# Turning the modulated rows inside the out projection, with the router product in two halves

**Profile.** How to read it: one execution, slowest core, us unless ns; L and a number is a source line. 1 busy time by engine, 2 the same in 40 slices (tenths; PEclk the granted TensorE clock), 3 DMA queues, 4 the chain that set the end, 5 groups by cost and what they waited for, 6 DMA issues and landing times.

```text
span 2140.8 us, 32065 instructions
## 1 busy us (share of the span) xinstructions
PE 1984.1 (93%) x9082; PEld 1498.8 (70%) x9082; DVE 1602.0 (75%) x2191; ACT 1298.0 (61%) x1931; POOL 467.9 (22%) x598
## 2 busy tenths in 40 slices
PE   5899998888999999999996899978999999999995
PEld 3545554466888888888873687366888888888872
DVE  1166664466999999999986443374999999999986
ACT  2213333125889888988881321123898888889871
POOL 2000001031333333333320000021333333333320
PEclk9999999989999999999998899978999999999998
DMA  9243544226999999999989331035999999999957
GB/s 339 82 177 133 213 187 148 95 92 241 371 383 386 388 378 370 375 370 371 377 308 337 95 89 30 7 134 197 364 365 370 390 392 399 376 383 383 374 212 277
DMA packets 185955, 586.53 MB, mean 274 GB/s; under 512 B 41166, under 2 KB 75006, under 8 KB 160689
## 3 DMA queue, kind: packets, MB, share of 16 engines
q1 hardware_dynamic: 145664, 529.52, 66.5%
q0 software_dynamic: 40240, 56.36, 7.3%
HBM read 597.18 MB, written 74.53 MB: 314 GB/s over the span
## 4 chain that ended last, share of the span: by engine, by line
PE 87%; DVE 7%; DMA 3%; ACT 2%; issue 1%; SPq 0%; DVEq 0%; POOLq 0%; ACTq 0%
PE pp L645 20%; PE pp L647 20%; PE pp L646 20%; PE pp L942 5%; PE pp L827 5%; PE pp L720 3%; PE pp L801 2%; PE pp L969 2%; PE pp L657 2%; PE pp L773 2%; PE pp L886 1%; PE pp L704 1%; DMA adax<-in_ada_w 1%; PE pp L794 1%; PE pp L926 1%
## 5 line engine op out<-in xcount | busy, mean ns | idle before, releaser
L1443 DVE TENSOR_TENSOR wl<-adaw,wh 128x1024 fp32r<-128x1024 f32 x520 | 613.4, 1220 | 47.8 <-ACT wh L1129 47.1
L1129 ACT ACTIVATE wh<-adaw 128x1024 fp32r<-128x1024 f32 x532 | 540.6, 1085 | 20.0 <-PE pp L647 19.6
L645 PE MATMUL pp<-wh,xTh 128*128 128x512 f32 x1040 | 420.3, 404 | 11.9 <-DVE xTl L1565 11.9
L646 PE MATMUL pp<-wl,xTh 128*128 128x512 f32 x1040 | 409.4, 394 | 0.0
L647 PE MATMUL pp<-wh,xTl 128*128 128x512 f32 x1040 | 408.6, 393 | 0.0
L1443 DVE TENSOR_TENSOR wl<-raw,wh 128x1024 fp32r<-128x1024 f32 x260 | 307.0, 1222 | 39.0 <-ACT wh L1129 38.8
L614 POOL DMA_INDIRECT rows_of_experts<-yo,yid x130 | 135.6, 1043 | 717.5 <-ACT yo L1181 706.4
L1129 ACT ACTIVATE wh<-raw 128x1024 fp32r<-128x1024 f32 x260 | 263.5, 1080 | 0.0
L645 PE MATMUL pp<-wh,hTh 128*128 128x512 f32 x552 | 229.2, 415 | 13.5 <-DVE hTl L1456 10.0
L645 PEld LDWEIGHTS pp<-wh,xTh 128*128 128x128 f32 x1040 | 198.6, 191 | 50.3 <-DVE xTl L1565 6.2
L647 PEld LDWEIGHTS pp<-wh,xTl 128*128 128x128 f32 x1040 | 197.2, 190 | 42.4
(11 more groups left out here) (295 smaller groups left out, 2682.4 us busy)
## 6 DMA issues: line engine op xcount, KB each, us to landing
adaw<-in_exp_w_gate SPq DMA_DIRECT2D x195, 512.0 KB, 5.4
adaw<-in_exp_w_up SPq DMA_DIRECT2D x195, 512.0 KB, 6.9
adaw<-in_exp_w_down SPq DMA_DIRECT2D x65, 1024.0 KB, 7.4
raw<-in_exp_w_down SPq DMA_DIRECT2D x65, 1024.0 KB, 7.5
adaw<-in_ada_w SPq DMA_DIRECT2D x22, 2048.0 KB, 7.5
raw<-in_exp_w_gate SPq DMA_DIRECT2D x65, 512.0 KB, 4.8
raw<-in_exp_w_up SPq DMA_DIRECT2D x65, 512.0 KB, 6.6
yl<-rows_of_experts SPq DMA_DIRECT2D x16, 1536.0 KB, 9.7
```

The source lines that it names most:

```text
L645: mmul(o, lh, rh, start=start, stop=False)
L646: mmul(o, lh, rl, start=False, stop=False)
L1129: nc.scalar.activation(wh[:, u, cols], raw(r)[:, cols], ACT.Copy).then_inc(s["whd" if u == 2 else "whg"], 1)
L1443: ins = V.tensor_tensor(wl[:, u, cols], raw(r)[:, cols], wh[:, u, cols].bitcast(f32), ALU.subtract)
```

**Starting point.**

| | value |
|---|---|
| median of three runs | 2142.93 us (2141.43 to 2144.34) |
| profiled execution, its own time | 2142.69 us |
| span of the profile | 2140.8 us |
| busy: PE, DVE, ACT, POOL | 93%, 75%, 61%, 22% |
| chain that ended last: PE, DVE, DMA, ACT | 87%, 7%, 3%, 2% |
| last product of the out projection ends (layer 0, layer 1) | 411.18 us, 1386.75 us |
| router's Sigmoid ends (layer 0, layer 1) | 435.55 us, 1411.23 us |

**Computes.**

```python
h = h + g1 * y                                   # y = mixer(...) @ w_out
f = modulate(rmsnorm(h, norm_ffn_w[i]), sh2, sc2)
...
scores = jax.nn.sigmoid((f @ router_w).astype(jnp.float32))      # 64 experts
sel = scores + router_bias
# top 2 of each of 8 groups summed, 4 groups kept, 6 experts of those chosen;
# rows sorted by expert into blocks of 128, experts run block by block
shared = (jax.nn.silu(f @ sw_gate) * (f @ sw_up)) @ sw_down
h = h + g2 * (routed + shared)
```

**Modification.**

- TensorE turns tile t (eight transposes into the two banks of `pp[l + t % 2]`) inside the out projection: tiles 0, 1 and 2 after the parts n = 3, 5 and 7, and tile 3 after the first half of the router product. ScalarE and VectorE copy and split each turned tile in two pieces of four k.
- The router product is made for tiles 0 and 1, then for tiles 2 and 3, each with 256 columns at a time instead of 512, into bank 6.
- VectorE calculates variance and modulated rows of a tile in one go, at the even parts.
- The router's weights are loaded once the layer's first part is read, and split inside the out projection; the shared expert's weights are loaded once the last part is computed, instead of when its rows are added.
- ScalarE's splits of the three shared units all stand behind the Sigmoid; before, one stood among the copies `fTh` and one just ahead of the Sigmoid. GpSimd's part is unchanged.

```diff
@@ sync: experts
-                sp.wait_ge(h_new, 2 * TT * (l + 1))
+                sp.wait_ge(y_g, 2 * TT * l + 1)
                 sp.dma_start(rw[:, :, :], a["router_w"][l]...
...
+                sp.wait_ge(y_ps, 2 * TT * (l + 1))
                 for u in range(2):
                     for j, name in enumerate(("sh_w_gate", "sh_w_up")):
                         half(u, name, j, u, a[name][l])
@@ tensor
+            def turn(l, t):
+                s = {k: v[l] for k, v in L.items()}
+                pe.wait_ge(s["f_done"], at(l, "f_done", t + 1))
+                if t >= 2:
+                    pe.wait_ge(s["fT_out"], at(l, "fT_out", 2 * (t - 1)))
+                for g in range(2):
+                    for k in range(KC // 2):
+                        kk = g * KC // 2 + k
+                        ins = nc.tensor.transpose(pp[l + t % 2][:, kk * P:(kk + 1) * P], acc[:, t, kk:D:KC], ident[:, :])
+                    ins.then_inc(s["fT_ps"], 1)
+
+            def router(l, half):
+                s = {k: v[l] for k, v in L.items()}
+                cols = slice(half * 2 * P, (half + 1) * 2 * P)
+                if half == 0:
+                    pe.wait_ge(s["rw_lo"], at(l, "rw_lo", 1))
+                pe.wait_ge(s["fT_out"], at(l, "fT_out", 4 * (half + 1)))
+                for k in range(KC):
+                    ins = split_mm(bank(6)[0:EXPERTS, cols], rwh[:, k, :], rwl[:, k, :], fTh[:, k, cols], fTl[:, k, cols], k == 0, k == KC - 1)
+                ins.then_inc(s["lg_ps"], 1)
...
                     part(n, 0 if n >= 2 else KC // 2, KC).then_inc(y_ps, 1)
+                    if n >= 3 and n % 2:
+                        turn(l, n // 2 - 1)
+                router(l, 0)
+                turn(l, TT - 1)
+                router(l, 1)
...
-                pe.wait_ge(s["f_done"], at(l, "f_done", TT))
-                def router(k):
...
-                    return split_mm(bank(2)[0:EXPERTS, :], rwh[:, k, :], rwl[:, k, :], fTh[:, k, :], fTl[:, k, :], k == 0, k == KC - 1)
-                for k in range(KC):
-                    if k >= 2:
-                        router(k - 2)
-                    for t in range(TT):
-                        ins = nc.tensor.transpose(bank(k % 2)[:, t * P:(t + 1) * P], acc[:, t, k:D:KC], ident[:, :])
-                    ins.then_inc(s["fT_ps"], 1)
-                router(KC - 2)
-                router(KC - 1).then_inc(s["lg_ps"], 1)
@@ scalar: experts
+                def turned_hi(t):
+                    for g in range(2):
+                        act.wait_ge(s["fT_ps"], at(l, "fT_ps", 2 * t + g + 1))
+                        part = slice(g * KC // 2, (g + 1) * KC // 2)
+                        nc.scalar.activation(fTh[:, part, t * P:(t + 1) * P], pp[l + t % 2][:, g * HB:(g + 1) * HB].rearrange("p (k n) -> p k n", n=P), ACT.Copy).then_inc(s["fT_hi"], 1)
...
-                act.wait_ge(s["rconst_in"], at(l, "rconst_in", 32))
-                nc.scalar.activation(rwh[:, :, :], rw[:, :, :], ACT.Copy).then_inc(s["rw_hi"], 1)
+                    if t == 0:
+                        act.wait_ge(s["rconst_in"], at(l, "rconst_in", 32))
+                        nc.scalar.activation(rwh[:, :, :], rw[:, :, :], ACT.Copy).then_inc(s["rw_hi"], 1)
+                    else:
+                        turned_hi(t - 1)
+                turned_hi(TT - 1)
...
-                for k in range(KC):
-                    act.wait_ge(s["fT_ps"], at(l, "fT_ps", k + 1))
-                    nc.scalar.activation(fTh[:, k, :], bank(k % 2), ACT.Copy).then_inc(s["fT_hi"], 1)
-                    if k == KC // 2:
-                        split(0, 0, cn.shared_arrived(0), None)
+                act.wait_ge(s["lg_ps"], at(l, "lg_ps", 2))
+                nc.scalar.activation(scT[:, :], bank(6)[0:EXPERTS, :], ACT.Sigmoid).then_inc(s["sc_out"], 1)
+                split(0, 0, cn.shared_arrived(0), None)
                 split(1, 1, cn.shared_arrived(1), None)
-                act.wait_ge(s["lg_ps"], at(l, "lg_ps", 1))
-                nc.scalar.activation(scT[:, :], bank(2)[0:EXPERTS, :], ACT.Sigmoid).then_inc(s["sc_out"], 1)
                 split(2, 2, cn.shared_arrived(2), None)
@@ vector: residual
+                def turned_lo(t):
+                    for g in range(2):
+                        dve.wait_ge(s["fT_hi"], at(l, "fT_hi", 2 * t + g + 1))
+                        part = slice(g * KC // 2, (g + 1) * KC // 2)
+                        V.tensor_tensor(fTl[:, part, t * P:(t + 1) * P], pp[l + t % 2][:, g * HB:(g + 1) * HB].rearrange("p (k n) -> p k n", n=P),
+                                        fTh[:, part, t * P:(t + 1) * P].bitcast(f32), ALU.subtract).then_inc(s["fT_out"], 1)
...
-                    if n >= 2:
-                        (rows if n % 2 else variance)(t - 1)
+                    if n == 3:
+                        dve.wait_ge(s["rw_hi"], at(l, "rw_hi", 1))
+                        V.tensor_tensor(rwl[:, :, :], rw[:, :, :], rwh[:, :, :].bitcast(f32), ALU.subtract).then_inc(s["rw_lo"], 1)
+                    if n >= 2 and n % 2 == 0:
+                        variance(t - 1)
+                        rows(t - 1)
+                        if t >= 2:
+                            turned_lo(t - 2)
                 variance(TT - 1)
                 rows(TT - 1)
+                turned_lo(TT - 2)
+                turned_lo(TT - 1)
```

More of the change, by code:

```diff
@@ L267, in build @@
         u3_ps = sem("u3_ps"); cg_out = sem("cg_out"); z_out = sem("z_out"); o1_out = sem("o1_out")
-        PER = {"f_done": TT, "f_stored": 16 * TT, "fT_ps": KC, "fT_out": KC, "lg_ps": 1, "sc_out": 1, "st_ps": 1, "f_var": TT, "f_std": TT, "rt": 1,
+        PER = {"f_done": TT, "f_stored": 16 * TT, "fT_ps": KC, "fT_out": KC, "lg_ps": 2, "sc_out": 1, "st_ps": 1, "f_var": TT, "f_std": TT, "rt": 1,
                "rk_in": 1, "rk_ps": 1, "places": 1, "hot": 2 * TT * TOPK, "hot_used": TT * TOPK, "tables": 4, "be_ps": 1, "rconst_in": 32,
@@ L849, in experts @@
                 s = {k: v[l] for k, v in L.items()}
-                pe.wait_ge(s["f_done"], at(l, "f_done", TT))
-                def router(k):
-                    if k == 0:
-                        pe.wait_ge(s["rw_lo"], at(l, "rw_lo", 1))
-                    pe.wait_ge(s["fT_out"], at(l, "fT_out", k + 1))
-                    return split_mm(bank(2)[0:EXPERTS, :], rwh[:, k, :], rwl[:, k, :], fTh[:, k, :], fTl[:, k, :], k == 0, k == KC - 1)
-                for k in range(KC):
-                    if k >= 2:
-                        router(k - 2)
-                    for t in range(TT):
-                        ins = nc.tensor.transpose(bank(k % 2)[:, t * P:(t + 1) * P], acc[:, t, k:D:KC], ident[:, :])
-                    ins.then_inc(s["fT_ps"], 1)
-                router(KC - 2)
-                router(KC - 1).then_inc(s["lg_ps"], 1)
                 pe.wait_ge(s["sc_out"], at(l, "sc_out", 1))
@@ L1433, in experts @@
                 s = {k: v[l] for k, v in L.items()}
-                dve.wait_ge(s["rw_hi"], at(l, "rw_hi", 1))
-                V.tensor_tensor(rwl[:, :, :], rw[:, :, :], rwh[:, :, :].bitcast(f32), ALU.subtract).then_inc(s["rw_lo"], 1)
                 cn = Counts(dve, l)
@@ L1444, in split @@
                     ins.then_inc(s["w_d" if u == 2 else "w_gu"], 1)
-                for k in range(KC):
-                    dve.wait_ge(s["fT_hi"], at(l, "fT_hi", k + 1))
-                    V.tensor_tensor(fTl[:, k, :], bank(k % 2), fTh[:, k, :].bitcast(f32), ALU.subtract).then_inc(s["fT_out"], 1)
                 def hidden(b, n):
```

**Estimate beforehand.** The stage's end was taken as bound by a serial chain, with most of the Sigmoid's 9.5 us gain lost behind GpSimd's splits. 3 us per layer gives -6 us, or -2.6 without VectorE turns: 2137.3 us, range 2133.5 to 2143.0.

**Effect.** Change in run time: -0.23%.

| | before | after |
|---|---|---|
| median | 2143.82 us (2141.01 to 2145.57) | 2138.84 us (2134.43 to 2142.06) |
| ratio of the times, 95% interval | | 0.9977 (0.9969 to 0.9986) |
| span of the profiled execution | 2140.8 us | 2138.4 us |
| layer 0: last out product ends, Sigmoid ends, rank products start | 411.2, 435.55, 451.40 us | 413.85, 428.46, 451.03 us |
| layer 1: the same | 1386.75, 1411.23, 1427.02 us | 1387.00, 1401.62, 1424.19 us |

The account below looks back on a forecast made before the run.

Parts of the forecast that it names:

- Two turns of 0.9 us inside the projection, its end near 413.0 us: Out projection, layer 0: two of three tile turns, 0.9 us each, precede its last part, moving its end from 411.2 to 413.0.
- The Sigmoid near 426, 13 us behind the last product: Router chain after the projection, layer 0: the Sigmoid would end near 426 instead of 435.55, 9.5 us sooner.
- the second half of the router product: Router product on TensorE, last tiles: some 3.3 us, estimated from 0.115 us of one transpose and more.
- Turn, copies and rests: Last tile, between its modulated rows and the router product's second half: transposes, copies and rests take some 3 us.
- the slower case: Router's second half at low clock, GpSimd's splits end at 445, no VectorE turn between: 2 us lost per layer, 2147 us; chance 0.08.
- The Sigmoid itself 0.6 us: ScalarE, behind the router product: the Sigmoid operation alone takes 0.6 us of the chain.
- GpSimd's rests all start behind the Sigmoid and end near 442: GpSimd, layer 0: three weight splits of 4.57 us each start from about 428, end near 442, only 1.3 us sooner.
- VectorE is let in between GpSimd's operations, so that about 2 of its 8.3 us are done when the last one ends: VectorE's expert choice ahead of the rank products: turns between splits complete about two of 8.3 us; rank products start near 448.
- 3 us gained in each layer at the rank products, and everything behind them moves along: Rank products, both layers: 3 us sooner each if VectorE gets a turn, otherwise 1.3; what follows moves along unchanged.

**Why the prediction was right, and which sizes were off.**

**The main cause.** The change brings the router's Sigmoid nearer to the last out product, from 24.4 us behind it to 14.6, in each of two layers, and yet the kernel gains only 5.0 us (2143.82 to 2138.84). Of these 9.8 us in a layer the two turns inside the projection take 1.8, and most of the rest, 6.7 us, is lost to GpSimd. It subtracts the rests of the shared expert's weights in three operations of 4.54 us, and the change lets all three start only behind the Sigmoid, where before one was through and one under way. While one of them runs, VectorE's small operations of the expert choice stand still: gsum, idxf and geq take 2.95, 3.40 and 4.66 us in the kernel after, each ending within 0.2 us behind a GpSimd operation, and 0.22, 0.18 and 0.29 us with GpSimd's work cut to a sixteenth. In the kernel before only gsum waited, 3.80 us, and idxf and geq took 0.19 and 0.30. So 6.7 us were added in layer 0 and 7.0 in layer 1, and 1.3 us are left of the gain in each when the rank products start. With GpSimd's work cut to a sixteenth in both kernels the same change is worth 12.7 us (2138.09 to 2125.35); that is 7.7 more and not the whole 13.7, largely because TensorE's shared products then end last ahead of the rank products.

By the Trainium skill, SBUF — State Buffer, section "Who interferes with whom", VectorE and GpSimd share a pair of SBUF ports as an exclusive lock, which the one that issues first holds for its whole instruction. A VectorE instruction with two SBUF inputs needs the pair against a GpSimd instruction that reads SBUF, and so do a cast or a `tensor_scalar` in a two-port mode; a `tensor_reduce` never does. The traces agree: the two-input gsum and geq and the cast idxf waited, and with twelve short GpSimd operations the `tensor_scalar` on gmask did (0.82 us for 0.18); in which mode the cast and the `tensor_scalar` ran no trace shows. The reduction that writes gmask took 0.29 us in the midst of GpSimd's work (the kernel with twelve short GpSimd operations), and the subtraction `fTl`, whose first input lies in PSUM, took 0.69 to 0.70 us beside GpSimd in the kernel before.

**Step by step.**

- *Two turns of 0.9 us inside the projection, its end near 413.0 us.* Right: 0.89 us each. The end at 413.85 is 0.85 later only because this execution began the projection 0.89 later (363.75 against 362.86).
- *The Sigmoid near 426, 13 us behind the last product.* Missed by 1.6 us: it took 14.6. The mis-sized term is the second half of the router product, put at 3.3 us from the pace of transposes at the full clock. It took 5.4 us, a matmul of 256 columns every 0.213 us, where the first half had one every 0.115: the granted clock was 1.00 in the first half's stretch and 0.50, that is 1.2 GHz, in 422 to 428 us, after TensorE had been idle 2.3 and 1.6 us around the turn of tile 3. Turn, copies and rests took 2.7 us where 3 were put. The prediction left the low clock out of its sum and kept it for the slower case, at 0.08; it came about (the last of GpSimd's operations ended at 444.1, near the 445 of that case), but VectorE got its turns between GpSimd's operations, which that case left out.
- *The Sigmoid itself 0.6 us.* Right, and for a reason that was not written down: the table load of 1.28 us, which stood in the chain before (ScalarE was busy with a split until then), runs at 421.57 us while ScalarE waits for the product.
- *GpSimd's rests all start behind the Sigmoid and end near 442.* Right in mechanism; they ended at 444.1, later by the Sigmoid's 1.6 us and by the later start of the stage, 0.9.
- *VectorE is let in between GpSimd's operations, so that about 2 of its 8.3 us are done when the last one ends.* Right: 6.7 us lay between the end of geq and the rank products, so 1.6 were done. Cut into pieces of a quarter, GpSimd's operations held VectorE's for 0.9 to 1.3 us each, so it is the length of one operation that sets a wait.
- *3 us gained in each layer at the rank products, and everything behind them moves along.* Too high: counted from the start of the projection in layer 0 they come 1.3 us sooner (87.3 against 88.5 us), and counted from the last out product 3.1 us sooner, from which the two turns of 0.89 us are to be taken. Up to the first expert product layer 0 wins another 1.1 us; layer 1 gains 1.3 at the rank products and loses 0.2 of it behind them. The two profiled executions thus explain 3.5 of the 5.0 us, which the measured interval (3.0 to 6.6) allows; whether the rest is more than scatter stays open. That the forecast of 5.6 us came so close to the measured 5.0 is in part luck: with the Sigmoid 1.6 us later than it was put, the 3 us that the prediction gave a layer come down to about 1.4, and the profiles show 1.3; the rest came from behind the rank products, which the prediction said would move along unchanged, and from differences that no trace accounts for.

**What the parts of the change are worth.** The gains below cannot be added up, as each part was taken out or put in alone. Moving ScalarE's two splits behind the Sigmoid is the costly part: put into the kernel before alone it costs 9.0 us, and with the two splits put ahead of the Sigmoid again the changed kernel takes 2128.89 us, 10 less. The halving of the router product is what pays for it: with the product in one piece behind the last turn the kernel takes 2145.74 us, 6.9 more. The earlier load of the shared weights was not undone by itself. In the kernel after, ScalarE's first split starts right behind the Sigmoid at 428.35 us without waiting for data, so an earlier arrival has nothing to shorten there; with the splits ahead of the Sigmoid it would count, as ScalarE then waited 1.51 us for the first unit and 0.77 for the second in layer 0.

**What to carry to other kernels.**

Work that GpSimd does beside the chain is not off the chain while VectorE runs a series of small dependent operations: each that has two inputs in SBUF, or is a cast or a `tensor_scalar`, can wait for the whole of a GpSimd operation, here 4.5 us for one that needs 0.2 to 0.3. Before an early result is bought, look what the order of each engine puts behind it: here 10 us lay in the place of two weight splits in ScalarE's order, twice what the whole change brought. And judge an experiment from the delay inside the stage, since the stage began at times up to 4.9 us apart in executions of kernels that are the same up to there.

**What the runs showed of the hardware that was not expected.**

- The wait for GpSimd is booked as VectorE's own busy time, in the duration of the waiting instruction (idxf 3.40 us against 0.18), not as idle time, and the chain of waits names VectorE. Only the ends that coincide with GpSimd's betray it.
- A cast of 32 elements on each partition waits as the two-input operations do, 3.40 us for 0.18. A `tensor_scalar` of the same size took 0.82 us for 0.18 between GpSimd's short operations, while the reduction just ahead of it took its usual 0.29.
- With the same work in four pieces each, GpSimd's subtractions took 15.75 us instead of 13.62.
- In the profiled execution of the kernel after, layer 0, TensorE's granted clock stood at 0.50 through the whole second half of the router product, 5.4 us, after idle stretches of only 2.3 and 1.6 us with a turn of eight transposes between them. In the kernel before, idle times of 1.0 and 0.7 us in the router product, and 2.2 us ahead of the turn of the scores, were not followed by a lower clock (0.23 us for a matmul of 512 columns on either side). The second half is not always slow to its end: in layer 1 of the kernel with GpSimd's work cut to a sixteenth its last matmuls came every 0.115 us again, and it took 4.6 us.
